# Two of the seven weight operands of the branch product are added up in HBM ahead of time, and two others are made from them

## The chip, the cores and the metric

The kernel runs as one program on all 8 cores of one Trainium2 chip. Each core takes 1024 of the 8192 tokens. The metric is the device time in microseconds of the slowest core, as the median of several executions.

## The reference, cut to what matters

```python
h = rmsnorm(x, norm_w)                                   # x: (2, 4096, 4096)
proj = einsum('bsd,de->bse', h, w_in)                    # 4096 -> 20480 columns
u_p, z_p, u_c, b_c, c_c, z_c, g_logit = split(proj)      # 6 x 2048, and 2 x 4096 gate logits
y_pool = causal_multiscale_pool(u_p, pool_w, pool_scale) * silu(z_p)
y_conv = causal_gated_shortconv(u_c, b_c, c_c, conv_w, conv_b) * silu(z_c)
ys = stack([y_pool, y_conv], axis=2)
br = einsum('bsnc,ncd->bsnd', ys, w_branch)              # two products of 2048 x 4096
merged = sum(sigmoid(g_logit + gate_b) * br, axis=2)
x = x + einsum('bsd,de->bse', merged, w_out)             # 4096 -> 4096
return rmsnorm(x, final_norm_w)
```

## The kernel before

Every product of a matrix is cut in two by two blocks and done with seven products instead of eight (M1 to M7, `NT = 7`). A **group** is one pair of 128-column strips of a weight matrix. `GROUPS` lists 129 of them in the order in which TensorE (PE) takes them: groups 0 to 80 are `w_in` (kinds `gt`, `up`, `zp`, `uc`, `cc`, `bc`, `zc`, `gl`, `gh`), groups 81 to 112 are the 32 branch groups `("br", 0..31)`, and groups 113 to 128 are `w_out`. A full group has 7 x 16 matmuls of 128x512; the groups `gl`, `gh`, `br`, `wl` and `wh` have half as many, 7 x 8.

A group's weights come as four blocks, 11, 12, 21 and 22, into the SBUF tensor `WR`. The seven products take seven operands (`weights`): T3 = 12 - 22, T1 = 11 + 22, the block 22 itself (M5), T7 = 21 + 22, T4 = 21 - 11, T6 = 11 + 12, and the block 11 itself (M2), in that order of products: M3, M1, M5, M7, M4, M6, M2. T3, T1 and T4 lie in shared places that are written anew for each group; T7 and T6 are written over the blocks 21 and 12. VectorE (DVE) makes all five: `sums_first(g + 1)` (T3, then T1), then `c11(g)`, then T4, T7 and T6. In groups with a halo (`up`, `uc`, `cc`) T7 and T6 are made later, and PE waits for all four blocks before it begins the group.

DVE's program is one list. Iteration g is: `c21_c22(g - 1)`, three additions out of PSUM; `first_use(g - 1)`, which uses the group's result; `c12(g)`; `sums_first(g + 1)`; `c11(g)`; `sum_t4(g + 1)`, `sum_t7(g + 1)`, `sum_t6(g + 1)`. For a branch group `first_use` is `br_gate`: four multiplications by the gate, which SyncE (SP) has brought back from the HBM tensor `gate_hold` into one of four places (`BIG`, `BIG`, `PL`, and pieces of `WR` and `PW`). For a group of branch 1 there follow four additions of branch 0's product (`m_raw`) and five operations on 128x512 bf16 tiles (`m_tiles`). Groups 81 to 85 are of branch 0, groups 86 to 107 alternate, and groups 108 to 112 are all of branch 1.

GpSimd (POOL) issues every weight load, in one queue and in order. `weights_in(g, which)` waits until PE has done the product that last used the place (`BEFORE[g]`, two full groups back or four half groups), then loads f32 from HBM and casts to bf16. Behind the four loads of group g, from group 4 on, the queue issues the **staging** copies of `staged_at(g)`, one and two by turns: `stage` copies weights that are needed later from f32 to a bf16 tensor in HBM. The branch weights are the entries `("wbs", n, part)`: part 0 copies the blocks 11 and 12 of branch group n, part 1 the blocks 21 and 22, from `wbr` to `wbr_half`. There are 64 of them, issued in groups 12 to 54; in groups 55 to 70 the 24 copies of `w_out` follow. Each staging copy has 128 rows of 2048 elements, 8 KB read and 4 KB written per row:

```python
dst = wbs_d[n][2 * part:2 * part + 2].rearrange("k (q a) c -> (k q) (a c)", a=2)
src = wbr_d[n][2 * part:2 * part + 2].rearrange("k (q a) c -> (k q) (a c)", a=2)
p.dma_start(out=dst, in_=src, max_dma_last_dim=8192).then_inc(staged, 16)
```

Nobody waits on the semaphore `staged` until the loads of group 75, the first that reads a staged tensor. The rows of a load into `WR` are like those of a staging copy: 128 rows of 8 KB f32.

ScalarE (ACT) copies the results of M3, M1 and M4 out of PSUM; its line L758 is the copy after M3, once per group, and serves below as the mark of a group.

Of the kernel before, what the change touches and what calls it, by code (L numbers as in the profile page):

```python
# [43 lines left out]
NT = 7  # L44
# [73 lines left out]
for _k, _i in GROUPS[:NA]:  # L118
    SCALED_BEFORE.append(SCALED_BEFORE[-1] + (_k != "gl"))

HALOS_BEFORE = [0]
for _k, _i in GROUPS:
# [20 lines left out]
def staged_at(g):  # L143
    return STAGED[3 * (g - STAGE_FROM) // 2:3 * (g + 1 - STAGE_FROM) // 2] if g >= STAGE_FROM else []


# [4 lines left out]
def build_program():  # L151
# [22 lines left out]
    with es:  # L174
# [248 lines left out]
        def tensor_program(t):  # L423
# [94 lines left out]
            for g in range(NG):  # L518
# [27 lines left out]
                product(g, M5, "B", True, ("12", 1, True, pe_h12) if halo else None)  # L546
                t.wait_ge(t7_made, g + 1)
                t.wait_ge(s1_copied, g + 1)
# [3 lines left out]
                product(g, M4, "D", True)  # L552
                t.wait_ge(t6_made, g + 1)
                t.wait_ge(s3_copied, g + 1)
# [254 lines left out]
        def vector_program(v):  # L809
# [9 lines left out]
            def loaded(g, which):  # L819
                v.wait_ge(w_in[4 * PLACE[g] + RAW[which]], 16 * TURN[g])  # L820

            def sum_t3(g):
                n = wcols(g)
                if GROUPS[g] == ("wo", 3):
                    v.wait_ge(m_raw, 64)
                loaded(g, "22")
                loaded(g, "12")
                if g:
                    v.wait_ge(pe_prod, NT * (g - 1) + M3 + 1)
                else:  # L830
                    v.wait_ge(x_squared, 32)
                    v.wait_ge(h_copied, 32)
                sub(shared(0, n), raw(g, "12", n), raw(g, "22", n)).then_inc(t3_made, 1)
# [7 lines left out]

            def sums_first(g):
                sum_t3(g)
                sum_t1(g)
# [382 lines left out]
            for g in range(NG):  # L1227
# [21 lines left out]
                c11(g)  # L1249
                if g + 1 < NG:  # L1250
                    sum_t4(g + 1)
# [208 lines left out]
        def gpsimd_program(p):  # L1460
            def weights_in(g, which):
# [16 lines left out]
                if g < 2:  # L1478
                    p.wait_ge(pe_first, 2 * (4 * g + RAW[which] + 1))
                else:  # L1480
                    after = {"22": M7, "21": M7, "12": M6, "11": M2}[which]
                    p.wait_ge(pe_prod, NT * BEFORE[g] + after + 1)
# [24 lines left out]
            for g in range(2, NG):  # L1507
                if GROUPS[g] == ("gl", 29):
                    p.wait_ge(staged, 16 * len(STAGED))
                for which in RAW_ORDER:  # L1510
                    weights_in(g, which)
                for name, n, part in staged_at(g):
                    stage(name, n, part)
# [150 lines left out]
```

## Time and profile before

| | us |
|---|---|
| median of 3 runs | 2892.25 (2892.16 to 2933.36) |
| the profiled execution | 2893.06 |
| span of its slowest core (core 4) | 2891.5 |
| spans of the 8 cores | 2883.6 to 2891.5 |
| granted TensorE clock, mean | 0.991 to 0.993 |
| PE busy, of the span | 2805.9 (97%) |
| DVE busy | 1896.2 (66%) |

The span runs from the first to the last instruction of a core; 1.6 us of the profiled execution lie outside it. The times of the views are microseconds from the span's start. Matmuls are pipelined, so that a matmul row is longer (0.38 us) than the distance from one matmul to the next.

### The profile page before, as it was taken

The numbers are of one execution on the slowest core, as the hardware profiler recorded it, in microseconds if no ns is written. First come the engines' busy times: TensorE is split into PE (matmuls) and PEld (weight loads), VectorE is DVE, ScalarE is ACT, GpSimd is POOL, SyncE is SP. The second block draws the span as 40 slices with busy tenths as digits, with TensorE's granted clock in tenths as the row PEclk, the third lists the DMA queues.
The fourth block names the chain that finished last, engine by engine and source line by source line (L and its number), as shares of the span: only waits on it lengthen the run. The fifth ranks groups of instructions, "written<-read, shape, count | busy, mean of one in ns | idle before, by whom it ended". The sixth has DMA issues, their size and how long they took to land.

```text
span 2891.5 us, 40409 instructions; the slowest of 8 cores (2883.6 to 2891.5 us)
## 1 busy us (share of the span) xinstructions
PE 2805.9 (97%) x14492; PEld 1304.0 (45%) x14492; DVE 1896.2 (66%) x2555; ACT 515.5 (18%) x752; POOL 369.2 (13%) x685
## 2 busy tenths in 40 slices
PE   6999999999999999999999999999999998999994
PEld 2444444444444444444444444444444443444453
DVE  7765666655675666756654444445889999866636
ACT  7411110111101111011111111111211111222221
POOL 0111111111111111111111111102111111100031
PEclk9999999999999999999999999999999999999997
DMA  9969899888898889787999999856977779887799
GB/s 266 185 100 151 117 133 131 120 140 128 128 130 142 120 130 131 118 144 110 136 154 165 164 164 163 154 128 192 292 224 224 224 231 298 218 190 172 188 297 304
DMA packets 173472, 499.25 MB, mean 173 GB/s; under 512 B 14944, under 2 KB 75744, under 8 KB 160096
## 3 DMA queue, kind: packets, MB, share of 16 engines
q0 software_dynamic: 85904, 307.28, 64.8%
q1 hardware_dynamic: 87376, 189.40, 20.7%
q8 instruction: 122, 2.00, 0.3%
q14 instruction: 70, 0.57, 0.1%
HBM read 638.57 MB, written 147.46 MB: 272 GB/s over the span
## 4 chain that ended last, share of the span: by engine, by line
PE 89%; DVE 4%; DMA 3%; issue 2%; ACT 1%; SPq 1%; DVEq 0%; POOL 0%; another core or an unknown queue 0%; ACTq 0%; POOLq 0%
PE ps L480 87%; DMA BIG<-x 2%; DMA BIG<-raw_hold 1%; DVE BIG L817 1%; PE ps L570 1%; DVE BIG L811 1%; DMA PW<-gate_hold 1%; PE ps L475 0%; DVE WR L811 0%; ACT BIG L655 0%; DVE WR L814 0%; PE ps L591 0%; DVE STG L811 0%; DVE SV L811 0%; ACT STG L798 0%
## 5 line engine op out<-in xcount | busy, mean ns | idle before, releaser
L480 PE MATMUL ps<-BIG,WR 128*128 128x512 bf16 x11984 | 2629.4, 379 | 10.2 <-DVE WR L814 10.2
L480 PEld LDWEIGHTS ps<-BIG,WR 128*128 128x128 bf16 x11984 | 1167.2, 98 | 1427.2 <-issue 16.9
L811 DVE TENSOR_TENSOR WR<-WR 128x2048 bf16<-128x2048 bf16 (+1 forms) x387 | 392.5, 1037 | 45.5 <-PE ps L475 44.3
L1483 POOL DMA_DIRECT2D WR<-win x300 | 159.2, 533 | 1647.8 <-PE ps L480 1605.2
L811 DVE TENSOR_TENSOR BIG<-ps,SV 128x512 f32<-128x512 f32 x292 | 194.5, 687 | 222.6 <-PE ps L480 210.7
L814 DVE TENSOR_TENSOR WR<-WR 128x2048 bf16<-128x2048 bf16 (+1 forms) x258 | 266.9, 1034 | 1.3 <-DMA WR<-win 1.1
L758 ACT ACTIVATE SV<-ps 128x512 f32<-128x512 f32 x129 | 77.1, 597 | 1036.1 <-PE ps L480 1036.1
L475 PE MATMUL ps<-hh,WR 128*128 128x16 bf16 x1536 | 261.4, 170 | 0.0
L916 DVE TENSOR_TENSOR SV<-SV,ps 128x512 f32<-128x512 f32 x129 | 88.5, 686 | 258.3 <-ACT SV L765 257.9
L765 ACT ACTIVATE SV<-ps 128x512 f32<-128x512 f32 x129 | 77.0, 597 | 855.4 <-PE ps L480 855.4
L924 DVE TENSOR_TENSOR SV<-SV,ps 128x512 f32<-128x512 f32 x129 | 88.3, 685 | 163.3 <-PE ps L480 163.3
L811 DVE TENSOR_TENSOR SV<-ps,SV 128x512 f32<-128x512 f32 x204 | 135.8, 686 | 67.7 <-PE ps L480 61.9
L817 DVE TENSOR_TENSOR BIG<-BIG,RS 128x1024 f32<-128x1024 f32 x148 | 174.5, 1221 | 5.5 <-DVE BIG L811 0.5
L475 PEld LDWEIGHTS ps<-hh,WR 128*128 128x128 bf16 x1536 | 146.6, 95 | 2.8
L760 ACT ACTIVATE SV<-ps 128x512 f32<-128x512 f32 x129 | 77.0, 597 | 303.1 <-PE ps L480 303.1
L1483 POOL DMA_DIRECT2D WR<-wbr_half x128 | 68.4, 536 | 318.4 <-PE ps L480 306.4
L501 PE MATMUL ps<-BIG,WR 128*128 128x512 bf16 x256 | 59.7, 390 | 21.5 <-ACT BIG L655 21.5
L811 DVE TENSOR_TENSOR BIG<-BIG 128x512 bf16<-128x512 bf16 (+3 forms) x97 | 70.6, 757 | 14.1 <-ACT BIG L655 8.6
L591 PE MATMUL ps<-BIG,WR 128*128 128x256 bf16 (+1 forms) x528 | 77.4, 308 | 1.9 <-DMA BIG<-raw_hold 1.9
L817 DVE TENSOR_TENSOR BIG<-BIG,SV 128x512 f32<-128x512 f32 (+1 forms) x109 | 75.7, 757 | 2.6 <-DMA BIG<-gate_hold 1.1
L1005 DVE SCALAR_TENSOR_TENSOR STG<-ps,prm_sb,BIG 128x512 bf16<-128x512 f32 x32 | 21.8, 744 | 78.5 <-DMA ys_hold<-STG 46.0
L591 PEld LDWEIGHTS ps<-BIG,WR 128*128 128x128 bf16 x528 | 51.6, 98 | 27.8 <-issue 3.0
(120 smaller groups left out, 1000.6 us busy)
## 6 DMA issues: line engine op xcount, KB each, us to landing
WR<-win POOLq DMA_DIRECT2D x300, 512.0 KB, 9.0
wbr_half<-wbr POOLq DMA_DIRECT2D x64, 512.0 KB, 13.9
WR<-wbr_half POOLq DMA_DIRECT2D x128, 256.0 KB, 7.1
gate_hold<-BIG SPq DMA_DIRECT2D x27, 1024.0 KB, 7.0
BIG<-x SPq DMA_DIRECT2D x26, 1024.0 KB, 17.9
WR<-wo POOLq DMA_DIRECT2D x40, 512.0 KB, 10.1
BIG<-gate_hold SPq DMA_DIRECT2D x17, 1024.0 KB, 13.2
ys_hold<-STG SPq DMA_DIRECT2D x16, 896.0 KB, 23.7
```

The source lines that it names most:

```text
L475: h = t.matmul(halo_bank(g)[:, ch * HALO:(ch + 1) * HALO], raw(g, which, 2048)[:, k * 128:(k + 1) * 128], hh[:, hk * HALO:(hk + 1) * HALO] ...
L480: ins = t.matmul(bank(g, name)[:, 0:TH], w[:, k * 128:(k + 1) * 128], operand(g, m, k), start=fresh and k == 0, stop=k == K - 1, skip_grou ...
L591: ins = t.matmul(dir_bank(f, r, ch)[:, 0:hi - lo], w[:, k * 128:(k + 1) * 128], tile(k, at)[:, lo % TH:lo % TH + hi - lo], start=half == 0 ...
L758: a.activation(out=S3[i], in_=bank(g, "A")[:, 0:TH], func=AF.Copy).then_inc(s3_copied, 1)
L760: a.activation(out=S1[i], in_=bank(g, "C")[:, 0:TH], func=AF.Copy).then_inc(s1_copied, 1)
L765: a.activation(out=S4[i], in_=bank(g, "D")[:, 0:TH], func=AF.Copy).then_inc(s4_copied, 1)
L811: return v.tensor_tensor(out=out, in0=in0, in1=in1, op=ALU.add)
L814: return v.tensor_tensor(out=out, in0=in0, in1=in1, op=ALU.subtract)
L817: return v.tensor_tensor(out=out, in0=in0, in1=in1, op=ALU.mult)
L916: v.tensor_tensor(out=D2, in0=S4[g % 2], in1=bank(g, "B")[:, 0:TH], op=ALU.subtract).then_inc(d2_made, 1)
L924: v.tensor_tensor(out=S1[g % 2], in0=S1[g % 2], in1=bank(g, "D")[:, 0:TH], op=ALU.subtract).then_inc(d1_made, 1)
L1483: p.dma_start(out=raw(g, which, wcols(g)), in_=src, max_dma_last_dim=8192).then_inc(w_in[4 * PLACE[g] + RAW[which]], 16)
```

## The change

After part 1 of a branch group's staging has been issued in group g - 1, group g issues one more DMA behind its four weight loads: it first waits on POOL until everything staged up to then has landed, then adds the f32 blocks 11 and 22 of `wbr` to the bf16 blocks 12 and 21 that lie in `wbr_half`. So `wbr_half` holds 11, T6 = 12 + 11, T7 = 21 + 22 and 22. There are 32 such DMAs, one in each of 32 of the groups 14 to 55, in runs of three groups with one group between, where the copies come one and two by turns.

For a branch group the loads then bring T6 and T7 in place of 12 and 21. DVE makes T1 = 11 + 22 first, then T3 = T6 - T1 and T4 = T7 - T1, and no T7 and T6: three additions of 128x1024 in place of five. T3 waits for T1 on a semaphore. PE waits for the loads where it waited for `t7_made` and `t6_made`. The load of the block 21 waits for M4 of the place's former group in place of M7: DVE reads that place for T4, and only M4 tells that T4 was made.

```diff
+def summed_at(g):
+    return [n for name, n, part in staged_at(g - 1) if name == "wbs" and part == 1]
+
+STAGED_BEFORE = [0]
+for _g in range(NG):
+    STAGED_BEFORE.append(STAGED_BEFORE[-1] + len(summed_at(_g)) + len(staged_at(_g)))
...
-                t.wait_ge(t7_made, g + 1)
+                if GROUPS[g][0] == "br":
+                    loaded(g, "21")
+                else:
+                    t.wait_ge(t7_made, MADE_BEFORE[g] + 1)
...
+            def branch_sums(g):
+                n = wcols(g)
+                loaded(g, "22")
+                loaded(g, "11")
+                v.wait_ge(pe_prod, NT * (g - 1) + M1 + 1)
+                add(shared(1, n), raw(g, "11", n), raw(g, "22", n)).then_inc(t1_made, 1)
+                loaded(g, "12")
+                v.wait_ge(t1_made, g + 1)
+                sub(shared(0, n), raw(g, "12", n), shared(1, n)).then_inc(t3_made, 1)
+
+            def branch_t4(g):
+                n = wcols(g)
+                loaded(g, "21")
+                v.wait_ge(pe_prod, NT * (g - 1) + M4 + 1)
+                sub(shared(2, n), raw(g, "21", n), shared(1, n)).then_inc(t4_made, 1)
...
             def sums_first(g):
+                if GROUPS[g][0] == "br":
+                    branch_sums(g)
+                    return
...
-                if g + 1 < NG:
+                if g + 1 < NG and GROUPS[g + 1][0] == "br":
+                    branch_t4(g + 1)
+                elif g + 1 < NG:
                     sum_t4(g + 1)
...
-                    after = {"22": M7, "21": M7, "12": M6, "11": M2}[which]
+                    after = {"22": M7, "21": M4 if GROUPS[BEFORE[g]][0] == "br" else M7, "12": M6, "11": M2}[which]
...
                 for which in RAW_ORDER:
                     weights_in(g, which)
+                if summed_at(g):
+                    p.wait_ge(staged, 16 * STAGED_BEFORE[g])
+                    for n in summed_at(g):
+                        p.dma_start(out=wbs_d[n][1:3].rearrange("k (q a) c -> k q (a c)", a=2),
+                                    in_=wbr_d[n][0:4:3].rearrange("k (q a) c -> k q (a c)", a=2), max_dma_last_dim=8192,
+                                    accum_op=ALU.add).then_inc(staged, 16)
                 for name, n, part in staged_at(g):
                     stage(name, n, part)
```

POOL's queue from the loads of group 13 to those of group 16, before:

```order
L1483 DMA WR<-win 128x2048 [waits pe_prod] x4
L1494 DMA wbr_half<-wbr 128x2048 x2
L1483 DMA WR<-win 128x2048 [waits pe_prod] x4
L1494 DMA wbr_half<-wbr 128x2048
L1517 DMA PW<-pw 128x2048 [waits pe_mix]
L1483 DMA WR<-win 128x2048 [waits pe_prod] x4
L1494 DMA wbr_half<-wbr 128x2048 x2
L1483 DMA WR<-win 128x2048 [waits pe_prod] x4
```

The same place after:

```order
L1523 DMA WR<-win 128x2048 [waits pe_prod] x4
L1534 DMA wbr_half<-wbr 128x2048 x2
L1523 DMA WR<-win 128x2048 [waits pe_prod] x4
L1555 DMA wbr_half<-wbr 2x64x2048 [waits staged]
L1534 DMA wbr_half<-wbr 128x2048
L1563 DMA PW<-pw 128x2048 [waits pe_mix]
L1523 DMA WR<-win 128x2048 [waits pe_prod] x4
L1555 DMA wbr_half<-wbr 2x64x2048 [waits staged]
L1534 DMA wbr_half<-wbr 128x2048 x2
L1523 DMA WR<-win 128x2048 [waits pe_prod] x4
```

A DMA of another shape, 2x64 rows where all the others have 128, and its wait stand ahead of the staging copy and of the next group's loads.

DVE in iteration 109, from `c12(109)` behind the nine additions of the first of the last five groups; `w4` to `w7` tell of the blocks 22, 21, 12 and 11 of group 110, before:

```order
L811 TENSOR_TENSOR SV<-ps,SV 128x512 [waits g_mul,s3_copied,pe_prod]
L814 TENSOR_TENSOR WR<-WR 128x1024 [waits w4,w6,pe_prod]
L811 TENSOR_TENSOR WR<-WR 128x1024 [waits w7,pe_prod]
L916 TENSOR_TENSOR SV<-SV,ps 128x512 [waits s4_copied]
L811 TENSOR_TENSOR SV<-ps,SV 128x512 [waits pe_prod,d2_made]
L814 TENSOR_TENSOR WR<-WR 128x1024 [waits w5,pe_prod]
L811 TENSOR_TENSOR WR<-WR 128x1024 x2
L924 TENSOR_TENSOR SV<-SV,ps 128x512 [waits pe_prod,s1_copied]
```

And after:

```order
L830 TENSOR_TENSOR SV<-ps,SV 128x512 [waits g_mul,s3_copied,pe_prod]
L830 TENSOR_TENSOR WR<-WR 128x1024 [waits w4,w7,pe_prod]
L833 TENSOR_TENSOR WR<-WR 128x1024 [waits w6,t1_made]
L954 TENSOR_TENSOR SV<-SV,ps 128x512 [waits s4_copied]
L830 TENSOR_TENSOR SV<-ps,SV 128x512 [waits pe_prod,d2_made]
L833 TENSOR_TENSOR WR<-WR 128x1024 [waits w5,pe_prod]
L962 TENSOR_TENSOR SV<-SV,ps 128x512 [waits pe_prod,s1_copied]
```

T3 (the subtraction, L814 before and L833 after) moves from the first to the second place, and the two additions behind T4 are gone.

## Rows read from the trace of the kernel before

**Rows 1.** The page: busy time by engine, and the DMA queues.

```profile
PE 2805.9 (97%) x14492; PEld 1304.0 (45%) x14492; DVE 1896.2 (66%) x2555; ACT 515.5 (18%) x752; POOL 369.2 (13%) x685
...
q0 software_dynamic: 85904, 307.28, 64.8%
```

**Rows 2.** Who waited for whom, PE, whole span: us in total, times, longest.

```profile
PE ps L501 <- ACT BIG L655: 21.5, 13, 9.7
PE ps L480 <- DVE WR L814: 10.2, 6, 3.9
PE ps L489 <- DVE STG L811: 8.4, 1, 8.4
PE ps L584 <- DVE STG L811: 6.4, 1, 6.4
```

**Rows 3.** Timeline of PE, 2380 to 2470: start, length, line; idle time before.

```profile
2402.71 12.25 PE L480 MATMUL ps<-BIG,WR 128*128 128x512 bf16 x56 [0.82 <-DVE WR L814]
2418.83 13.93 PE L480 MATMUL ps<-BIG,WR 128*128 128x512 bf16 x56 [3.87 <-DVE WR L814]
2433.62 12.25 PE L480 MATMUL ps<-BIG,WR 128*128 128x512 bf16 x56 [0.86 <-DVE WR L814]
2447.66 12.25 PE L480 MATMUL ps<-BIG,WR 128*128 128x512 bf16 x56 [1.79 <-DVE WR L814]
2461.49 8.79 PE L480 MATMUL ps<-BIG,WR 128*128 128x512 bf16 x40 [1.58 <-DVE WR L814]
```

**Rows 4.** Timeline of DVE in the iterations 109 and 110.

```profile
2401.67 0.68 DVE L814 TENSOR_TENSOR WR<-WR 128x1024 bf16<-128x1024 bf16 x1
2402.27 0.69 DVE L811 TENSOR_TENSOR WR<-WR 128x1024 bf16<-128x1024 bf16 x1
2402.87 0.68 DVE L916 TENSOR_TENSOR SV<-SV,ps 128x512 f32<-128x512 f32 x1
2403.66 0.69 DVE L811 TENSOR_TENSOR SV<-ps,SV 128x512 f32<-128x512 f32 x1
...
2409.03 2.50 DVE L817 TENSOR_TENSOR BIG<-BIG,SV 128x512 f32<-128x512 f32 x4 [1.08 <-DMA BIG<-gate_hold]
2412.87 2.50 DVE L811 TENSOR_TENSOR BIG<-PL,BIG 128x512 bf16<-128x512 f32 x4 [1.34 <-DMA PL<-gate_hold]
...
2417.75 0.68 DVE L814 TENSOR_TENSOR WR<-WR 128x1024 bf16<-128x1024 bf16 x1
```

**Rows 5.** Windows: PE, PEld, DVE, ACT, POOL busy, clock, DMA share, GB/s.

```profile
400.00:1000.00 600.00, 600.00 (x3346) 279.34 (x3345) 388.16 (x462) 74.62 (x120) 69.16 (x131) 1.00 0.88 130
1000.00:1440.00 440.00, 436.52 (x2469) 203.27 (x2467) 280.02 (x331) 54.26 (x88) 51.22 (x97) 1.00 0.84 127
1470.00:1700.00 230.00, 230.00 (x1067) 104.29 (x1066) 112.98 (x124) 39.44 (x50) 27.46 (x52) 1.00 0.99 164
...
2420.00:2440.00 20.00, 19.14 (x82) 8.24 (x81) 18.52 (x33) 2.99 (x5) 2.14 (x4) 0.93 0.99 337
```

**Rows 6.** Timeline of ACT: the copy after M3 in the groups 14, 55 and 56.

```profile
453.08 0.60 ACT L758 ACTIVATE SV<-ps 128x512 f32<-128x512 f32 x1 [10.17 <-PE ps L480]
...
1498.94 0.60 ACT L758 ACTIVATE SV<-ps 128x512 f32<-128x512 f32 x1 [9.76 <-PE ps L480]
1523.11 0.60 ACT L758 ACTIVATE SV<-ps 128x512 f32<-128x512 f32 x1 [9.76 <-PE ps L480]
```

**Rows 7.** Timeline of POOL in the same stretch: loads and staging copies.

```profile
1485.58 1.08 POOL L1483 DMA_DIRECT2D WR<-win  x2 [12.26 <-PE ps L480]
1492.48 0.53 POOL L1483 DMA_DIRECT2D WR<-win  x1 [5.81 <-PE ps L480]
1495.93 0.53 POOL L1483 DMA_DIRECT2D WR<-win  x1 [2.93 <-PE ps L480]
1496.45 0.53 POOL L1494 DMA_DIRECT2D wo_half<-wo  x1
```

**Rows 8.** The tile `wbr_half`, 300 to 1460: the 64 staging copies, and their landing.

```profile
L1494 POOL DMA_DIRECT2D wbr_half<-wbr x64: 524/529/536, 377.2 to 1448.1; - x64
...
DMA to landing us min/median/max: 9.6/13.9/22.3
```

**Rows 9.** The same tile over the whole span, its 128 loads into `WR` included.

```profile
DMA to landing us min/median/max: 2.8/8.5/22.3
```

**Rows 10.** DMA issues of the page: KB each, median us to landing.

```profile
WR<-win POOLq DMA_DIRECT2D x300, 512.0 KB, 9.0
```

More of the change, by code:

```diff
@@ L119 @@
     SCALED_BEFORE.append(SCALED_BEFORE[-1] + (_k != "gl"))
+MADE_BEFORE = [0]
+for _k, _i in GROUPS:
+    MADE_BEFORE.append(MADE_BEFORE[-1] + (_k != "br"))
 HALOS_BEFORE = [0]
@@ L552, in tensor_program @@
                 product(g, M4, "D", True)
-                t.wait_ge(t6_made, g + 1)
+                if GROUPS[g][0] == "br":
+                    loaded(g, "12")
+                else:
+                    t.wait_ge(t6_made, MADE_BEFORE[g] + 1)
                 t.wait_ge(s3_copied, g + 1)
@@ L820, in loaded @@
                 v.wait_ge(w_in[4 * PLACE[g] + RAW[which]], 16 * TURN[g])
+            def branch_sums(g):
[4 more added lines that the diff above has]
+                add(shared(1, n), raw(g, "11", n), raw(g, "22", n)).then_inc(t1_made, 1)
+                loaded(g, "12")
+                v.wait_ge(t1_made, g + 1)
[5 more added lines that the diff above has]
+                sub(shared(2, n), raw(g, "21", n), shared(1, n)).then_inc(t4_made, 1)
             def sum_t3(g):
@@ L842, in sums_first @@
             def sums_first(g):
+                if GROUPS[g][0] == "br":
+                    branch_sums(g)
+                    return
                 sum_t3(g)
@@ L1508, in gpsimd_program @@
                 if GROUPS[g] == ("gl", 29):
-                    p.wait_ge(staged, 16 * len(STAGED))
+                    p.wait_ge(staged, 16 * (len(STAGED) + 32))
                 for which in RAW_ORDER:
                     weights_in(g, which)
+                if summed_at(g):
[4 more added lines that the diff above has]
+                                    accum_op=ALU.add).then_inc(staged, 16)
                 for name, n, part in staged_at(g):
```

## The prediction

> **What bounds the kernel now.** I read the busy times first, then who waits for PE's sake, then the windows. PE is busy for 97% of the span [rows 1], and in all it waits little: 21.5 us at the start for x, and for DVE's weight sums 10.2 us in six waits [rows 2]. So PE bounds the kernel, and a change can only give back what is left of PE's waits, or add new ones. The reader is to see where those 10.2 us lie. The timeline of PE shows five of them in a row, 0.82, 3.87, 0.86, 1.79 and 1.58 us, each ahead of a first product M3 in the groups 110 to 114 [rows 3]. These are the iterations in which DVE has branch 1 every time. In the rest of the branch stage PE never waits. The second thing to see is the DMA side of the first stage: the 16 engines are busy for 0.88 and 0.84 of the time where branch weights are staged, and 0.99 in the stretch behind it, and PE does not wait there at all in the first and the third of these windows [rows 5]. The first stage has full DMA engines with PE covered; the branch stage has a full DVE.
>
> **What the change takes away.** Per branch group DVE loses two additions of 128x1024. From one start to the next such an addition takes 0.60 us (2401.67 to 2402.27, [rows 4]), so 1.20 us per group and 38 us over 32 groups. Groups 81 to 108 hide all of it: PE doesn't wait there. What counts is five iterations. There T3 now comes second, behind T1 and a wait on it: 0.60 us for T1 and some 0.19 us more for a wait on DVE's own result (the pair behind L916 starts 0.79 us apart where 0.60 is the rule, [rows 4]), so T3 comes 0.79 us later in its iteration. Iteration 109 wins about half a microsecond of its 0.82: 1.2 less 0.79. Iteration 110 wins nothing, since DVE waits there twice for gates that SP has to bring, until 2409.03 and 2412.87 [rows 4]; these transfers don't hang on DVE's sums, so T3 of group 111, now at 2417.75, comes at 2418.54, and PE's longest wait grows by 0.8 us. From there on two additions fewer and T1 ahead only once help: groups 112 and 113 win some 1 to 2 us in sum, while group 114's wait stays, as the sums of `w_out` groups are made as before. The tail in all gains 1 to 2 us; I take 2. Its bound is 9 us, the sum of the five waits, if the gates came earlier too, and 1 us lost if only the 0.79 counts. POOL's later load of block 21 (M4 in place of M7) has three groups of time, and costs nothing.
>
> **What it adds.** 32 accumulating DMAs, 1 MB of f32 read, 0.5 MB of bf16 read and written. Nothing of the kind is in the trace, so the price is bounded by rows. *A row of 8 KB.* In the full stretch a group lasts 24.17 us [rows 6], in which each engine takes 8 rows of each of 4 loads, of 1.5 staging copies and of the gate's 1 MB store: 52 rows in 0.99 of 24.17 us, 0.46 us per row [rows 5 to 7]. The best rate shown is 337 GB/s at a share of 0.99, 21.3 GB/s per engine, or 0.385 us for 8 KB [rows 5]. The new row reads 12 KB where a staging row reads 8. Low end 0.385 us (the second read hidden), high end 1.5 x 0.46 = 0.69 us; I take 0.48, near the staging row, since fewer engines at once crowd HBM less.
>
> *How many engines share it.* All transfers in the trace have 128 rows or partitions outermost and go over 16 engines, 8 rows each. The new one has two blocks outermost, and 64 rows in each. It is the one place where the new issue is unlike its neighbours, and no row shows what becomes of it. If it is dealt out by its outermost count, two engines take 64 rows each: 64 x 0.48 = 30.7 us, while fourteen have nothing of it. I take this case. The Trainium skill ("DMA: Bandwidth & Descriptors", "Why a DMA increments its semaphore by 16 and not by 1") states it: the number of engines is the largest up to 16 that divides the slowest dimension of both sides that isn't 1, so here 2. No run here shows it.
>
> *What then waits.* Behind the accumulating DMA the same queue holds the staging copies and the next group's loads, and their rows on the two engines stand behind its 64. The next accumulating DMA waits on POOL for all of them but the loads, so from one to the next pass: 30.7 us, then 1.33 staging copies on average x 8 rows x 0.46 = 4.9 us, then 2.8 us from issue to landing, the shortest shown [rows 9]. In all 38.4 us. A group of this stretch lasts (1523.11 - 453.08) / 42 = 25.5 us [rows 6]. The excess, 12.9 us, comes 32 times: 413 us. Loads are issued a group ahead (1495.93 for the group whose M3 ends at 1523.11, [rows 6, 7]), which hides the first of a run, and the group without one after each run pays some of it back; but POOL then stands still for the next loads as well, so I leave the sum as it is. The ends: 24.6 + 4.9 + 2.8 = 32.3 us, 6.8 x 32 = 218 us, and with slack used well as little as 60; and 44.2 + 4.9 + 2.8 = 51.9 us, 845 us.
>
> **The sum.** The profiled execution took 2893.06 us, 1.6 us of it outside the span, and lies 0.8 us above the median. 2893 + 413 - 2 = 3304, less 0.8: 3303, which I round to 3300 us. With the ends of the price 2950 to 3735.
>
> **The rivals.** *Spread over 16 engines, hidden.* Then each engine takes 8 rows, 3.1 to 5.5 us per group that has one. POOL's wait costs nothing: what it waits for was issued a group earlier, at least 24 us, and a staging copy lands after 13.9 us in the median and 22.3 at most [rows 8]; with 4 us ahead of it the longest would be 26, and behind the wait stand only staging copies until the next loads, 12.26 us later in the full stretch [rows 7]. For it: a load lands after 9.0 us in the median [rows 10] and is issued over 20 us ahead. Only the tail is left: 2891 us. This one ends on the other side, and decides as soon as the DMA keeps to about 10 us. *Spread, but the engines full.* In groups 14 to 55 they are idle for 0.12 to 0.16 of some 1070 us, about 145 us. 32 x 8 rows x 0.46 = 118 us fits in, at 0.69 us it is 177 and overflows by 32: 2925 us. Against it: a share of 0.99 went with no wait of PE [rows 5]. *The change gives its whole promise*, all five waits in the tail gone and nothing paid: 2883 us; against it stand the two waits for gates.
>
> **How the numbers follow.** Narrow DMA 0.62 (2950 to 3735), spread and hidden 0.28, spread and full 0.07, whole promise 0.03. What a measurement can tell from no change is about 2%, 58 us. Only the slow end of nothing reaches faster by 2%: 0.01. Within 2%: 0.28 + 0.03 and most of 0.07, with 0.02 for a narrow DMA that slack hides: 0.37. Slower: 0.62. The likeliest case's own range is 2950 to 3735. The range for 8 in 10 has to take in the spread case and leaves out the top of the narrow one: 2888 to 3650.
>
> **What the changed kernel's profile would show.** If I am right, the accumulating DMA lands after 30 us or more where a staging copy took 13.9; POOL waits on DMA `wbr_half` by many microseconds, which it never did; PE waits for loads or for sums that wait for loads between 450 and 1900; groups 14 to 55 last 38 us each where there is such a DMA, 25.5 where not; and GB/s falls in these slices. If the spread case is right, it lands in 10 to 20 us and the L758 marks keep their distances. In the tail, PE's wait ahead of group 111 should be some 4.7 us and that of 113 nearly gone. The forecast fails first if the DMA goes over more engines than two, and next if its row takes under 0.35 us: then 64 rows end in 22 us and the group covers them.

## The result, and the profile after

| | us |
|---|---|
| predicted | 3300 (2888 to 3650) |
| profiled execution, after | 3353.27 (before 2893.06) |
| spans of the 8 cores, after | 3314.8 to 3351.7 |
| ratio to before | 1.162, 95% interval 1.160 to 1.164 |
| granted TensorE clock, mean, after | 0.930 to 0.935 |

The ratio compares undisturbed runs of both kernels; several of the changed kernel's runs were disturbed, so the plain median of its five (3624 us) is no measure of the change.

The page of the profile after, core 6: busy times, the software queue, the chain that ended last by line, and two kinds of DMA issue with their median time to landing.

```profile
span 3351.7 us, 40409 instructions; the slowest of 8 cores (3314.8 to 3351.7 us)
PE 2865.2 (85%) x14492; PEld 1315.7 (39%) x14492; DVE 1861.5 (56%) x2491; ACT 516.2 (15%) x752; POOL 417.8 (12%) x717
...
q0 software_dynamic: 119184, 324.28, 56.4%
...
PE ps L493 57%; DMA WR<-win 14%; DMA wbr_half<-wbr 12%; PE ps L610 1%; DMA BIG<-x 1%; DVE BIG L836 1%; DVE BIG L830 1%; PE ps L589 1%; SPq L1366 0%; DVE WR L833 0%; POOL wbr_half L1555 0%; DMA raw_hold<-PW 0%; PE ps L488 0%; DVE WR L830 0%
...
WR<-win POOLq DMA_DIRECT2D x300, 512.0 KB, 26.4
wbr_half<-wbr POOLq DMA_DIRECT2D x96, 512.0 KB, 22.4
```

PE was idle for 486.5 us where it had been idle for 85.6, 400.9 more, and busy for 59.3 us more with the same 14492 matmuls: together the 460.2 us by which the span grew. A quarter of the chain is now transfers. The loads of `WR` land after 26.4 us in the median where it was 9.0 [rows 10]. The software queue has 33280 packets more [rows 1], 1040 for each of the 32 new DMAs. The page's line on packets, after and then before:

```profile
DMA packets 206751, 516.25 MB, mean 154 GB/s; under 512 B 44128, under 2 KB 104928, under 8 KB 193376
```

```profile
DMA packets 173472, 499.25 MB, mean 173 GB/s; under 512 B 14944, under 2 KB 75744, under 8 KB 160096
```

Those under 512 B grew by 29184, or 912 for each new DMA: beside its 128 rows of 4 KB it brings a crowd of tiny packets with it. The same 128 rows in another shape bring 16 (e1_wide below: 15456 under 512 B, 512 more than before for its 32 DMAs). What the narrow one has beyond that is 896 = 14 x 64: as many as if each of the fourteen other engines had got 64 tiny packets in place of rows.

Who waited for whom, in total, times, longest:

```profile
POOL wbr_half L1555 <- DMA wbr_half<-wbr: 602.9, 25, 43.2
DVE WR L833 <- DMA WR<-win: 555.6, 31, 32.0
PE ps L488 <- DVE SV L954: 235.4, 14, 24.9
PE ps L493 <- DVE WR L833: 112.3, 14, 18.8
...
PE ps L589 <- DVE SV L954: 41.8, 3, 26.2
...
```

Read it from the top down: POOL waits for the staged tensor (the kernel before has no such wait), the loads behind that wait come late, DVE waits for loads before it makes T3 (L833), and PE waits for DVE. L954 is the first operation of `c11`, which stands behind those weight sums in DVE's list, so it is late when they are. The three PE rows with DVE behind them are 389.5 of PE's 486.5 us of idle time; the same three rows of before (L475, L480, L570) came to 13.1.

Windows (PE, PEld, DVE, ACT, POOL busy, clock, DMA share, GB/s), to be laid beside [rows 5]:

```profile
400.00:1000.00 600.00, 440.04 (x2361) 198.86 (x2360) 263.73 (x316) 52.25 (x84) 67.18 (x105) 0.86 0.67 102
1000.00:1440.00 440.00, 327.75 (x1760) 149.28 (x1759) 200.33 (x240) 40.06 (x65) 50.02 (x78) 0.87 0.64 102
...
584.00:588.00 4.00, 2.44 (x6) 0.87 (x7) 3.90 (x6) 0.00 (x0) 1.78 (x2) 0.50 0.31 34
...
592.00:596.00 4.00, 4.00 (x20) 1.80 (x19) 0.00 (x0) 0.60 (x1) 0.00 (x0) 1.00 0.24 36
596.00:600.00 4.00, 4.00 (x20) 1.84 (x19) 1.03 (x2) 2.49 (x3) 0.00 (x0) 1.00 0.13 18
```

The share of the DMA engines fell from 0.88 and 0.84 to 0.67 and 0.64, and the rate from 130 and 127 to 102 GB/s, though there is more to move. The last row shows why: between 596 and 600 us the share is 0.13, two engines of sixteen. In the row above it the share is 0.24: at first two engines still bring up the loads that stood behind the sum before, while two others already work at the new sum. The granted clock of the first stretch was 0.86 where it was 1.00; PE stood still there for 160 of 600 us. In the pauses the clock is at 0.50, the lower of its two levels, 1.2 GHz (a window of such a pause stands with experiment e3), and the matmuls behind a pause still run at it for a while (584 to 588 us: PE busy for 2.44 us of 4, all at 0.50). That goes with the 59.3 us by which the same matmuls became longer.

POOL's timeline around one of the new DMAs (L1555; L1534 is a staging copy, L1523 a load):

```profile
583.82 1.42 POOL L1555 DMA_DIRECT2D wbr_half<-wbr  x1 [28.79 <-DMA wbr_half<-wbr]
584.67 1.11 POOL L1534 DMA_DIRECT2D wbr_half<-wbr  x1
603.66 1.11 POOL L1523 DMA_DIRECT2D WR<-win  x2 [17.88 <-PE ps L493]
610.55 0.53 POOL L1523 DMA_DIRECT2D WR<-win  x1 [5.78 <-PE ps L493]
614.01 0.53 POOL L1523 DMA_DIRECT2D WR<-win  x1 [2.92 <-PE ps L493]
627.37 1.43 POOL L1555 DMA_DIRECT2D wbr_half<-wbr  x1 [12.84 <-DMA wbr_half<-wbr]
```

The new DMA was issued at 583.82 and the next at 627.37, 43.6 us apart in a stretch whose groups take 25.5 us. Each of the two waited until something that had been staged was there. At 596 us, 12 us after the first issue, two engines still work alone.

The copy after M3 (L777, the mark of a group) in the groups 14 and 56, to be laid beside [rows 6]:

```profile
452.38 0.60 ACT L777 ACTIVATE SV<-ps 128x512 f32<-128x512 f32 x1 [10.17 <-PE ps L493]
...
1997.34 0.60 ACT L777 ACTIVATE SV<-ps 128x512 f32<-128x512 f32 x1 [30.66 <-PE ps L493]
```

Where those 42 groups took 1070.03 us [rows 6] they take 1544.96 on this core, 36.8 each. By core they take 1506 to 1545, in the mean 1524.5; before, 1069 to 1070 on every core. From group 56 to 108 both kernels take the same 856.4 us on this core. So the whole loss lies where the new DMAs are.

### The profile page after: what moved, and what is told of

Its sections match the earlier page's. It is cut to its first block, busy times and chain, and to the rows that moved or that the text cites. A ratio compares the mean times of both kernels' runs of the same rounds, so it can differ in the third digit from the quotient of the medians.

```text
span 3351.7 us, 40409 instructions; the slowest of 8 cores (3314.8 to 3351.7 us)
## 1 busy us (share of the span) xinstructions
PE 2865.2 (85%) x14492; PEld 1315.7 (39%) x14492; DVE 1861.5 (56%) x2491; ACT 516.2 (15%) x752; POOL 417.8 (12%) x717
## 4 chain that ended last, share of the span: by engine, by line
PE 60%; DMA 28%; another core or an unknown queue 5%; DVE 3%; issue 2%; POOL 1%; SPq 1%; ACT 0%; DVEq 0%; POOLq 0%; ACTq 0%
PE ps L493 57%; DMA WR<-win 14%; DMA wbr_half<-wbr 12%; PE ps L610 1%; DMA BIG<-x 1%; DVE BIG L836 1%; DVE BIG L830 1%; PE ps L589 1%; SPq L1366 0%; DVE WR L833 0%; POOL wbr_half L1555 0%; DMA raw_hold<-PW 0%; PE ps L488 0%; DVE WR L830 0%
## 5 line engine op out<-in xcount | busy, mean ns | idle before, releaser
L493 PE MATMUL ps<-BIG,WR 128*128 128x512 bf16 x11984 | 2679.9, 383 | 126.0 <-DVE WR L833 112.3
L493 PEld LDWEIGHTS ps<-BIG,WR 128*128 128x128 bf16 x11984 | 1178.1, 99 | 1579.4 <-issue 200.9
L833 DVE TENSOR_TENSOR WR<-WR 128x2048 bf16<-128x2048 bf16 (+1 forms) x258 | 267.3, 1036 | 559.7 <-DMA WR<-win 555.6
L488 PE MATMUL ps<-hh,WR 128*128 128x16 bf16 x1536 | 268.3, 175 | 253.4 <-DVE SV L954 235.4
L830 DVE TENSOR_TENSOR WR<-WR 128x2048 bf16<-128x2048 bf16 (+1 forms) x323 | 351.2, 1106 | 124.2 <-PE ps L488 65.7
L1523 POOL DMA_DIRECT2D WR<-win x300 | 171.7, 661 | 1361.8 <-PE ps L493 1329.2
L777 ACT ACTIVATE SV<-ps 128x512 f32<-128x512 f32 x129 | 77.0, 597 | 1490.1 <-PE ps L493 1490.1
L954 DVE TENSOR_TENSOR SV<-SV,ps 128x512 f32<-128x512 f32 x129 | 88.2, 684 | 196.6 <-ACT SV L784 196.5
L1555 POOL DMA_DIRECT2D wbr_half<-wbr x32 | 45.5, 1421 | 713.0 <-DMA wbr_half<-wbr 602.9
L1523 POOL DMA_DIRECT2D WR<-wbr_half x128 | 68.6, 536 | 318.2 <-PE ps L493 305.8
L514 PE MATMUL ps<-BIG,WR 128*128 128x512 bf16 x256 | 60.6, 395 | 20.1 <-ACT BIG L674 20.1
L589 PE MATMUL ps<-PL,PW 128*128 128x512 bf16 x128 | 37.9, 456 | 45.4 <-DVE SV L954 41.8
## 6 DMA issues: line engine op xcount, KB each, us to landing
WR<-win POOLq DMA_DIRECT2D x300, 512.0 KB, 26.4
```

Source lines behind the costliest of these rows:

```text
L488: h = t.matmul(halo_bank(g)[:, ch * HALO:(ch + 1) * HALO], raw(g, which, 2048)[:, k * 128:(k + 1) * 128], hh[:, hk * HALO:(hk + 1) * HALO] ...
L493: ins = t.matmul(bank(g, name)[:, 0:TH], w[:, k * 128:(k + 1) * 128], operand(g, m, k), start=fresh and k == 0, stop=k == K - 1, skip_grou ...
L777: a.activation(out=S3[i], in_=bank(g, "A")[:, 0:TH], func=AF.Copy).then_inc(s3_copied, 1)
L830: return v.tensor_tensor(out=out, in0=in0, in1=in1, op=ALU.add)
L833: return v.tensor_tensor(out=out, in0=in0, in1=in1, op=ALU.subtract)
L954: v.tensor_tensor(out=D2, in0=S4[g % 2], in1=bank(g, "B")[:, 0:TH], op=ALU.subtract).then_inc(d2_made, 1)
```

## The experiments

The table gives for each kernel the time that its 42 groups 14 to 56 and its 11 groups 108 to 119 took, by the marks of [rows 6], in the mean of the eight cores. A time of a kernel is that of its profiled execution. Before ran beside each group of kernels at medians of 2891.9 to 2897.3 us.

| kernel | us | 14 to 56 | 108 to 119 | ratio to before, 95% interval |
|---|---|---|---|---|
| before | 2893.06 | 1069.8 | 146.2 | |
| after | 3353.27 | 1524.5 | 141.2 | 1.162 (1.160 to 1.164) |
| e2_no_sum | 2890.12 | 1069.8 | 144.8 | 0.9982 (0.9958 to 1.0006) |
| e3_narrow_copy | 3092.06 | 1257.4 | 141.7 | one run |
| e5_copies_first | 3126.35 | 1305.2 | 141.9 | one run |
| e4_two_halves | 3018.15 | 1188.5 | 143.2 | one run |
| e1_wide | 2929.98 | 1110.2 | 141.2 | 1.0163 (1.0137 to 1.0189) |
| e6_wide_copy | 2908.31 | 1080.9 | 144.5 | 1.0033 (1.0000 to 1.0067) |
| e7_last_five | 2900.44 | 1075.0 | 144.7 | 1.0021 (1.0000 to 1.0041) |
| e8_five_gates | 2898.92 | 1074.4 | 143.8 | 1.0017 (0.9988 to 1.0045) |
| e9_gates_alone | 2894.31 | 1069.5 | 147.0 | 1.0001 (0.9985 to 1.0017) |
| e10_late_sums | 2892.76 | 1069.7 | 145.8 | 0.9995 (0.9967 to 1.0023) |

### Is it the accumulating DMA at all, and is it its shape?

`e2_no_sum` leaves the 32 sums and their waits out and keeps everything else, the short list of DVE included. What is added up in HBM is missing from its result.

```diff
-                if summed_at(g):
-                    p.wait_ge(staged, 16 * STAGED_BEFORE[g])
-                    for n in summed_at(g):
-                        p.dma_start(out=wbs_d[n][1:3]..., accum_op=ALU.add).then_inc(staged, 16)
```

> The changed kernel without the 32 accumulating DMAs and their waits; the sums are left out, so the blocks 12 and 21 are loaded as they are and the branch product is another one. It gives the worth of DVE's two additions fewer by itself. My step (the gates hold the tail): 1 to 2 us under before, 2891. Rival (the tail's waits go altogether): 6 to 8 us under before, 2885 to 2887. If the accumulating DMAs cost anything besides their narrow spread, this kernel is faster than the wide one by that.

Measured 2890.12, and 1069.8 us in the groups 14 to 56: all of the loss goes with the 32 DMAs. What is left is the step in the tail alone, 146.2 to 144.8 us. PE ahead of the groups 110, 111 and 112:

```profile
2401.32 12.25 PE L493 MATMUL ps<-BIG,WR 128*128 128x512 bf16 x56 [0.25 <-issue]
2416.99 13.93 PE L493 MATMUL ps<-BIG,WR 128*128 128x512 bf16 x56 [3.43 <-DVE WR L833]
2435.15 35.20 PE L493 MATMUL ps<-BIG,WR 128*128 128x512 bf16 x149 [4.22 <-DVE WR L833]
```

And DVE in the iteration ahead of group 112, where it multiplies by the gate:

```profile
2424.39 1.90 DVE L836 TENSOR_TENSOR WR<-WR,SV 128x512 f32<-128x512 f32 x3 [3.96 <-DMA PW<-gate_hold]
```

On this core they are 0.25, 3.43 and 4.22, against 0.82, 3.87 and 0.86 on before's core 4 [rows 3], and the wait of group 113 is gone. The sum of them hardly moves: the wait of group 112 grew by what the others lost. DVE waits 3.96 us for a gate there, so on this core a gate transfer sets that wait, and not DVE's additions.

`e1_wide` changes nothing but the order of the dimensions, so that 64 stand outermost in place of 2. The same 128 rows are added.

```diff
-p.dma_start(out=wbs_d[n][1:3].rearrange("k (q a) c -> k q (a c)", a=2),
-            in_=wbr_d[n][0:4:3].rearrange("k (q a) c -> k q (a c)", a=2), ...
+p.dma_start(out=wbs_d[n][1:3].rearrange("k (q a) c -> q k (a c)", a=2),
+            in_=wbr_d[n][0:4:3].rearrange("k (q a) c -> q k (a c)", a=2), ...
```

> The changed kernel with the accumulating DMA's dimensions in another order, 64 outermost and the two blocks inside it; same bytes, same rows, same wait. Theory A (64 rows in a line on two engines set the time): dealt out over 16 engines each takes 8 rows, and the 460 us go; the time comes to 2886 to 2893 us, groups 14 to 56 take 1070 us again. Rival B (the adding itself, or POOL's wait for what is staged, is the price however the rows are spread): most of the 460 us stay, over 3100 us. Rival C (spread, but the DMA engines are then full): about 2925 us.

Measured a ratio of 1.0163: of some 455 us in the groups 14 to 56, 414 go with the shape. This settles the main question. The 40 us that stay were expected by the rival, not by me. Core 1's windows, to be laid beside [rows 5], and its waits; then the one row of before that answers to the first:

```profile
400.00:1000.00 600.00, 574.64 (x3193) 265.81 (x3192) 363.91 (x434) 69.95 (x114) 85.49 (x143) 0.98 1.00 138
1000.00:1440.00 440.00, 428.26 (x2416) 198.78 (x2415) 274.58 (x324) 53.66 (x87) 61.67 (x104) 0.99 1.00 138
```

```profile
DVE STG L1043 <- DMA ys_hold<-STG: 76.2, 4, 23.0
...
POOL wbr_half L1555 <- DMA wbr_half<-wbr: 36.7, 11, 7.6
...
PE ps L488 <- DVE SV L954: 16.6, 2, 8.7
PE ps L493 <- ACT BIG L802: 11.9, 2, 8.7
```

```profile
DVE STG L1005 <- DMA ys_hold<-STG: 46.0, 4, 13.4
```

The engines are now full, 1.00 where 0.88 and 0.84 were, and the rate of 138 GB/s is all that they give with these transfers. POOL's wait is short (36.7 us in all, none over 7.6). What comes late by this trace is a transfer of another queue: the stores of `ys_hold` out of `STG`, for which DVE waits before it writes the next tile. No run took that wait away. Those four waits grew from 46.0 to 76.2 us, the longest from 13.4 to 23.0, and PE loses 9 to 12 us at four places only, in the intervals from mark 18, 28, 31 and 44 on. A mean slack of 145 us didn't help: the stores come 16 times only, and what counts is the room when one comes.

### What does the narrow DMA cost, and by which way?

`e3_narrow_copy` keeps shape, place and wait of the changed kernel and drops `accum_op`: the blocks 11 and 22 are copied over 12 and 21, and nothing is added.

```diff
-                                    ..., max_dma_last_dim=8192, accum_op=ALU.add).then_inc(staged, 16)
+                                    ..., max_dma_last_dim=8192).then_inc(staged, 16)
```

> The changed kernel with the 2x64 DMA as a plain casting copy, without the addition: the blocks 11 and 22 are copied over 12 and 21, so the branch product is another one. Theory A (rows in a line on two engines): the shape costs, 218 to 400 us over before, 3110 to 3290 us, as 64 rows at 0.385 to 0.46 us stand in line. Rival B (the addition is dear, or the second read): under 100 us over before.

Measured 3092.06, just under the 3110 that I gave as the low end, since a row costs less than I took. The narrow shape costs 188 us in the groups 14 to 56 even without adding, and adding makes it 455. The windows of e3 (core 3), the second of them one in which two engines work alone:

```profile
400.00:1000.00 600.00, 528.68 (x2811) 240.19 (x2810) 331.71 (x401) 62.25 (x100) 72.21 (x127) 0.94 0.79 121
712.00:716.00 4.00, 4.00 (x20) 1.84 (x19) 1.41 (x2) 0.00 (x0) 0.24 (x1) 1.00 0.13 27
```

And of the changed kernel one in which the two engines are through with the new DMA and bring up what stood behind it; PE pauses, and its clock is at 0.50:

```profile
568.00:572.00 4.00, 0.00 (x0) 0.00 (x0) 0.00 (x0) 0.00 (x0) 0.00 (x0) 0.50 0.13 27
```

These give the price of a row. Rows write 4 KB each. Two engines alone move 27 GB/s, 13.5 KB per us and engine, which is 0.30 us per row, where rows are copied; between 596 and 600 us, where they are added up, it is 18 GB/s and 0.455 us. An added row costs half again, as what it reads does: 12 KB in place of 8. The trace also records each single row that an engine moves; between 580 and 598 us, on core 6 of the changed kernel, copied rows start 0.305 us apart on an engine and added ones 0.460. 64 rows are then 29 us in place of 19.

`e5_copies_first` takes the sum out of POOL's chain: it is issued behind the staging copies and has a semaphore of its own, on which nobody waits until the loads of group 75.

```diff
                 if summed_at(g):
                     p.wait_ge(staged, 16 * STAGED_BEFORE[g])
-                    (the sum, then_inc(staged, 16))
                 for name, n, part in staged_at(g):
                     stage(name, n, part)
+                for n in summed_at(g):
+                    (the sum, then_inc(sums_in, 16))
```

> The changed kernel with its narrow 2x64 DMA, but the staging copies of a group are issued ahead of the accumulating DMA, which has a semaphore of its own; POOL then waits for copies that no longer stand behind the sums. Theory A1 (POOL's wait closes the chain: sum, copies behind it, next sum): only the loads stand behind the 64 rows, 32 us and some 9 us of loads against two groups' time, and most of the 460 us go, under 2960 us. Rival A2 (the rows in line on the two engines delay the loads by themselves): more than half stays, over 3120 us.

Measured 3126.35 and 235 us in the groups 14 to 56: half of the loss goes when the sum leaves POOL's chain, and half stays. The loads' rows on the two engines stand behind the 64 all the same, and POOL still waits 162.3 us for copies (602.9 in the changed kernel); how the half that stays divides between the two, no run shows. POOL's wait and, with its own semaphore, the landing of the new DMA:

```profile
POOL wbr_half L1534 <- DMA wbr_half<-wbr: 162.3, 18, 25.4
```

```profile
L1558 POOL DMA_DIRECT2D wbr_half<-wbr x32: 1388/1416/1451, 425.8 to 1692.5; - x32
...
DMA to landing us min/median/max: 36.0/41.5/54.9
```

The same view of the changed kernel:

```profile
L1555 POOL DMA_DIRECT2D wbr_half<-wbr x32: 1409/1420/1440, 425.4 to 1933.4; - x32
...
DMA to landing us min/median/max: 6.7/8.1/10.2
```

Here is a trap in reading. In the changed kernel the sum "lands" after 8.1 us, although two engines work on it alone 12 us after its issue; with its own semaphore it lands after 41.5. The changed kernel's sum and its copies count on one semaphore, `staged`. The Trainium skill ("DMA: Bandwidth & Descriptors", "Why a DMA increments its semaphore by 16 and not by 1") says that in GpSimd's queue all 16 engines post their increment whatever the shape, and that with two DMAs in flight on one semaphore the count of one can be filled by early engines of the other. That reading agrees with the 8.1 and the 41.5 here; no run shows the single increments.

`e4_two_halves` issues the sum as two DMAs of 2x32 rows.

```diff
-                    for n in summed_at(g): (one DMA, rows 0 to 127 of each block)
+                    for n in summed_at(g):
+                        for lo in (0, 64): (one DMA, rows lo to lo + 63 of each block)
```

> Each accumulating DMA cut in two of 2x32 rows, issued one behind the other; same rows in all. Theory A with engines taken in turn: the halves lie on different pairs, 32 rows x 0.5 = 16 us, with 4.9 and 2.8 us 23.7 us per pass, under the group's 25.5 us: within 30 us of before. If both halves fall on the same two engines: unchanged, about 3350 us. Rival B: unchanged or more, for one more issue each.

Measured 3018.15, and 119 us lost where I expected 30 at most. The two halves did fall on different engines: where nothing else is under way, four engines work (core 6).

```profile
560.00:564.00 4.00, 4.00 (x20) 1.84 (x19) 3.76 (x9) 0.00 (x0) 0.43 (x1) 1.00 0.26 37
```

It is the pass, the time from one group's sum to the next group's, that I had too short: 23.7 us, where 30.9 were measured in the mean of the eight cores, over the 25.5 of a group. The trace's records of single rows divide those 30.9: 6.1 us from the issue to the first added row, 20.2 to the end of the last one, and 4.6 for the copies behind them and their landing. I had 0, 16 and 7.7. The start of a DMA is missing from the prediction too (below).

### What does adding cost once it is spread?

> As e1_wide, but the 32 DMAs copy the f32 blocks 11 and 22 over the bf16 blocks and add nothing, so T6 and T7 are wrong in the output. It tells what the adding costs once the rows are dealt over sixteen engines. Theory F (the DMA engines are full in the groups 14 to 55, and what a row takes of them is the price): the narrow copy came to 33 us from one to the next where the narrow sum came to 42, so a copied row takes some 0.375 us where a summed one takes 0.50; 32 x 8 rows x 0.125 = 32 us of engine time less than with the sums, so the 40 us that the wide sums cost in the groups 14 to 55 shrink to 8 to 20 us, 2900 to 2913 in all. Rival W (it is the waits of POOL that cost in e1_wide, in the four groups in which PE stood still, whatever the rows take): 35 to 45 us stay, 2927 to 2938.

```diff
-(as e1_wide, accum_op=ALU.add)
+(as e1_wide, without accum_op)
```

Measured 11.2 us in the groups 14 to 56 where the wide sums cost 40.4, inside the 8 to 20 of the theory that the engines are full. Core 4:

```profile
400.00:1000.00 600.00, 589.61 (x3288) 273.72 (x3287) 380.14 (x453) 73.41 (x118) 79.12 (x146) 0.99 1.01 142
1000.00:1440.00 440.00, 435.10 (x2461) 202.59 (x2460) 281.16 (x333) 54.25 (x88) 59.14 (x110) 1.00 1.00 142
```

The share is at its top here as well, 1.01 and 1.00, and the rate 142 GB/s. A full share alone doesn't say what is lost: it was 0.99 in [rows 5] with no loss, and 11 and 40 us here. What grows with the loss is the longest wait for one of the stores of `ys_hold`: at most 13.4 us on any core before, 17.8 to 21.7 here, 22.5 to 26.7 in e1_wide. The sum of these waits says less: here it is 57.8 us on core 4 and 19.3 on core 7, less than the 46.0 of before's core 4 though that core lost 8 us.

### Can the promise in the tail be had?

The additions that count are those of the last five branch groups. `e7_last_five` sums in HBM for those alone, wide, and uses the short list of DVE for them alone; the sums lie in the groups 50 to 55.

```diff
+SUMMED_FROM = 27
 def summed_at(g):
-    return [n for name, n, part in staged_at(g - 1) if name == "wbs" and part == 1]
+    return [n for name, n, part in staged_at(g - 1) if name == "wbs" and part == 1 and n >= SUMMED_FROM]
```

> The wide accumulating DMA, and DVE's shorter sums, for the last five branch groups alone (n from 27 on); the other 27 are as before. Theory A (what the wide form costs is full DMA engines in groups 14 to 55): 5 sums in place of 32 add 2.5 MB of reading and writing each third group or so at the very end of that stretch, and the 40 us go; the tail's gain stays, so 2885 to 2892 us. Rival B (each sum costs by its wait or its place): 5/32 of 47 us, some 7 us, stays.

Ratio 1.0021. The tail gained 1.5 us, and 5.2 were lost, at one place, the interval from mark 55. In size that is what rival B gave (some 7 us), in place it isn't one loss per sum. Core 1, PE, what DVE waited for ahead of it, and the window:

```profile
1524.56 35.65 PE L498 MATMUL ps<-BIG,WR 128*128 128x512 bf16 x155 [5.04 <-DVE WR L838]
```

```profile
1523.08 1.23 DVE L838 TENSOR_TENSOR WR<-WR 128x2048 bf16<-128x2048 bf16 x1 [12.84 <-DMA WR<-win]
```

```profile
1480.00:1540.00 60.00, 54.97 (x247) 24.32 (x245) 24.76 (x27) 10.21 (x13) 5.85 (x11) 0.94 1.03 161
```

The last sums run into the stretch in which the engines are full anyway [rows 5], and the loads that stand behind them come late.

`e8_five_gates` adds a change of SP: its seven reloads of merged tiles, which stood in one piece ahead of gate transfers, go in two pieces of four and three. `e9_gates_alone` is the kernel before with that change only.

```diff
-                    for t in range(NT): (reload merged tile t)
+                    merged_back(range(4))
...
+                if n == LAST_ZERO + 1:
+                    merged_back(range(4, NT))
```

> As the last five, and SP issues three of the seven reloads of merged tiles (TILES 4 to 7) behind the gates of branch group 28 in place of ahead of them. My step of the prediction was that these gates, not DVE's sums, hold M3 of group 111. If so, the gates land 5 us or more earlier, and the waits ahead of groups 111 and 112 shrink: 3 to 6 us under the last five alone, 2882 to 2887 us. Rival: the DMA engines are full there, the gates land no earlier, no difference.

> The kernel before with SP's reloads split in the same way and nothing else. DVE's own excess of 13.9 against 12.1 us in the last five groups stays, so waits of 1 to 2 us per group stay: 2 to 5 us under before, 2887 to 2890 us. If gates and sums each hold the tail in turn, this and the shorter sums together give more than either by itself.

Ratios 1.0017 and 1.0001. In e8 the interval from mark 110, 13.9 to 17.1 us before, became 12.9, and the next became 18 to 21: the wait moved to the next gates. The DMA engines are at 0.99 there [rows 5], and that fits the rival: the order of the transfers only chooses which of them is late. Both gave nothing.

`e10_late_sums` puts e7's five sums behind the loads of the groups 72 to 76.

```diff
 def summed_at(g):
-    return [n for name, n, part in staged_at(g - 1) if name == "wbs" and part == 1 and n >= SUMMED_FROM]
+    return [g - 72 + SUMMED_FROM] if 72 <= g < 77 else []
...
+                if GROUPS[g] == ("br", SUMMED_FROM):
+                    p.wait_ge(sums_in, 16 * 5)
```

> Base: e7_last_five (wide sums and the short list of DVE for the last five branch groups alone). The five sums are issued behind the loads of the groups 72 to 76, when all staging is over, in place of the groups 50 to 55; the loads of branch group 27 wait for them on a semaphore of their own. In the kernel before, the DMA engines are busy for 0.62 and 0.49 of the time between 1880 and 2000 us, where the groups 72 to 76 lie. Theory F (the sums cost where the engines are full, and only there): the 5 us that e7_last_five lost ahead of group 56 go, the groups 14 to 56 last 1070 us as before, the five sums are hidden, and what is left is the 1.4 us that the shorter list of DVE gave in the groups 108 to 119: 2890 to 2893, 1 to 2 us ahead of before. Rival L (the sums delay the loads of the branch groups or the stores of the products wherever they stand): 3 to 10 us lost in the groups 72 to 85, 2895 to 2902.

The groups 14 to 56 are back at 1069.7 us, and the groups 56 to 108 take 856.4 as before: five sums cost nothing where there is room. The windows (core 1) show them as a share of 0.92 and 0.80 in place of the 0.62 and 0.49 that I read for the same windows of before, and they land after 12.7 us in the median:

```profile
1880.00:1940.00 60.00, 60.00 (x279) 27.20 (x278) 30.65 (x34) 9.31 (x13) 8.58 (x13) 1.00 0.92 152
1940.00:2000.00 60.00, 60.00 (x279) 27.20 (x278) 30.06 (x40) 11.21 (x15) 13.10 (x23) 1.00 0.80 180
```

```profile
L1562 POOL DMA_DIRECT2D wbr_half<-wbr x5: 1042/1044/1491, 1884.7 to 1960.1; - x5
...
DMA to landing us min/median/max: 11.1/12.7/22.0
```

The ratio is 0.9995, with an interval that holds both 1 and the 0.4 us that the tail gained. No version here beats the kernel before by what can be measured.

## Why the prediction came out as it did

- **Two engines.** Right. The window at a share of 0.13, the tiny packets, and 414 us gone with the order of the dimensions show it (e1). So the trace agrees with the rule of the Trainium skill that the prediction took it from ("DMA: Bandwidth & Descriptors", "Why a DMA increments its semaphore by 16 and not by 1").
- **A row, 0.48 us.** Two engines alone give 0.455 (18 GB/s), or 0.460 by the single rows, within 5%. The high end of the range, half again a copied row, had the right factor on too dear a base: 0.46 was the price of a row with all engines busy, alone it is 0.30 (e3).
- **From one sum to the next, 38.4 us.** Near in total, but not in its terms. The records of single rows give, for the 21 distances inside a run of three, in the mean of the eight cores, 41.7 us: 4.5 from POOL's issue to the first added row, 32.2 for the 64 rows, 5.1 for the copies behind them and their landing. The prediction has no term for the first, 30.7 for the second (64 x 0.46 would be 29.4; the rows come more slowly while the other engines are full too), and 7.7 for the third, which was too much: 3.7 were measured behind a sum with one copy, 6.5 with two. So the step that failed is the missing start of the DMA, and the dear landing hid part of it.
- **The next group's loads.** Their rows stand behind the 64 on the two engines and come late for DVE and PE, as I had it. They don't hold up the next sum, because that one falls on two other engines (the share of 0.24 between 592 and 596 us) and its first row comes 4.3 us after its issue in the median.
- **413 us for 32 passes.** Measured 455 in the mean of the cores and 475 on the slowest, which the metric takes. On that core, by the first and last issue, (1933.4 - 425.4) / 31 = 48.6 us lie between two sums, gaps included; the prediction's figures give (21 x 38.4 + 10 x 63.9) / 31 = 46.6. The miss is (48.6 - 46.6) x 31 = 62 us: passes inside a run took 42.3 in place of 38.4, those over a gap 61.9 in place of 63.9. That these two errors have opposite signs was luck. Seen from PE, its waits grew by 401 us, less than the 413, and 59 more are matmuls at a lower clock, for which the prediction has no term. These are two accounts of the same miss and don't add up; how much a steady clock would have given back no run tells, since PE would have waited longer in part.
- **Marks.** I wrote 38 us for a group with a sum and 25.5 without. The mean of 36.8 fits (35.3 by those figures), the single ones don't: the distances vary, as a halo group waits for all four blocks and the next makes good.
- **Landing of 30 us or more.** The changed kernel's row says 8.1, by the semaphore that it shares; e5 says 41.5. By the single rows the changed kernel's last added row ends 36.7 us after the issue in the mean, so the 30 or more were right.
- **The tail, 2 us.** Half right. The sum gained 1.4 us in e2. The single steps, on core 6 after:

```profile
2876.35 12.25 PE L493 MATMUL ps<-BIG,WR 128*128 128x512 bf16 x56 [0.23 <-issue]
2890.28 12.25 PE L493 MATMUL ps<-BIG,WR 128*128 128x512 bf16 x56 [1.69 <-DVE WR L833]
2904.29 24.48 PE L493 MATMUL ps<-BIG,WR 128*128 128x512 bf16 x112 [1.76 <-DVE WR L833]
2930.35 4.91 PE L493 MATMUL ps<-BIG,WR 128*128 128x512 bf16 x22 [1.58 <-DVE WR L833]
```

The groups 110, 111, 112 and 114 wait. Group 110 waits 0.23 (0.82 less some half a microsecond: right), 113 no more (right), and 111 waits 1.69 where I wrote 4.7: this wait goes by the gate transfers, which differ from core to core and run to run; in e2 it is 3.43. The changed kernel's tail is 5 us shorter than before in the mean (141.2), four of its cores at 138.5 to 139.2. Why its gates come sooner than in e2 wasn't tested and stays open. The table has a hint: tails of 141.2 to 143.2 us are those of the kernels whose cores are 13 us or more apart by then (after, e1, e3, e4, e5; some 40 us in the changed kernel), and where they keep within 8 us of each other the tail is 143.8 us or more. The cores' transfers may collide less when they are apart.
- **The rivals.** The spread case was mis-sized: I gave 0.28 to hidden (2891) and 0.07 to full (2925), and e1 came to 2930. The argument for hidden, that a share of 0.99 went without a wait, held for the groups behind 56 alone; where DVE waits for stores of `ys_hold`, a share of 1.00 cost time at once.

## What to carry to other kernels

Before a DMA is added, look at the outermost dimension of both its sides: 2x64 rows and 64x2 rows are the same work, and here the order was worth 414 us. Price a DMA on few engines from its issue on: its start, its rows, the copies behind them and their landing. Then ask which loads stand behind its rows on the same engines, since a load ends with its slowest share. A stretch at full DMA share loses time first where another queue's store guards a buffer, so look for the longest wait on a store, not at the mean slack; and put extra transfers where the share is low.

## What the runs showed of the hardware

- The new DMA costs POOL 1.42 us to issue when narrow and adding, 0.83 when narrow and copying (e3), 1.05 wide and adding, 0.62 wide and copying (e6), where a plain copy of 128 rows takes 0.53.
- With two engines alone, a copied row of 8 KB read and 4 KB written takes 0.30 us and an added one 0.455; with all sixteen busy a copied row took 0.46 before (an estimate from 52 rows per engine in a group of 24.17 us at a share of 0.99).
- From POOL's issue of the narrow adding DMA to its first row 4.5 us pass in the mean (1.42 of them the issue itself). One such DMA and the next lie on different pairs of engines: the share is 0.24 where both are at work, and 0.26 in e4_two_halves, where two are issued together.
- PE's granted clock fell to 0.86 in the mean of 400 to 1000 us, with pauses of up to 26 us. The same matmuls cost 59.3 us more over the span.
